# A projection pass in which the statistics of the next token block stand behind the third product group instead of the first

### Which function is being tuned?

```python
def rms_norm(x, g):
    xf = x.astype(jnp.float32)
    y = xf * lax.rsqrt(jnp.mean(xf * xf, axis=-1, keepdims=True) + RMS_EPS)
    return (y * g.astype(jnp.float32)).astype(x.dtype)
...
u = rms_norm(h, norm_mix_pre[l])
(q_n, kc_n, vc_n, ks_n, vs_n, kw_n, vw_n, g_n,
 q_s, k_s, v_s, gate_a, gate_b) = jnp.split(u @ w_in[l], IN_OFFSETS, axis=-1)
```

### What was edited?

In each block, `stat(tb + 1)` is issued on TensorE after the third product group (`p_ks`) and no longer after the first (`p_kcn`). Nothing else differs.

```diff
                             mm = PE.matmul(pp[:], WK[:, kc, 128 * i:128 * i + 128], u[:, kc, :], start=(kc == 0), stop=(kc == 7))
                         mm.then_inc(mm_done, 1)
-                        if i == 0 and tb + 1 < NB:
+                        if i == 2 and tb + 1 < NB:
                             stat(tb + 1)
                     if tb == 0:
                         PE.wait_ge(ww_in, 16)
```

### What did one profiled run look like?

The page is one execution under the profiler, slowest core; times in us unless marked ns, Lnnn a source line. Parts: engine busy times, 40 slices in busy tenths (PEclk is TensorE's granted clock), DMA queues, the critical chain, the costliest instruction groups (busy, mean ns, idle before and its releaser), DMA issues.

```text
span 2800.4 us, 48866 instructions; the slowest of 8 cores (2773.2 to 2800.4 us)
## 1 busy us (share of the span) xinstructions
PE 2653.3 (95%) x16114; PEld 1447.5 (52%) x16288; DVE 939.3 (34%) x2302; ACT 1702.5 (61%) x1892; POOL 87.4 (3%) x183
## 2 busy tenths in 40 slices
PE   6998898988999999999999999999979989999998
PEld 3554454423333333333333333333357878888887
DVE  4776672035543333123132130300013553223222
ACT  4544441135788888898898989799933442233222
POOL 0000000011000000000000000000000000000000
PEclk9999999968999999999999999999989999999999
DMA  8899877644332322212100000000153443011100
GB/s 224 238 254 229 236 216 186 153 78 76 64 56 49 50 46 44 39 24 41 35 9 16 9 14 9 6 5 5 68 202 96 129 159 121 31 35 43 46 16 31
DMA packets 218573, 237.05 MB, mean 85 GB/s; under 512 B 110544, under 2 KB 193616, under 8 KB 209216
## 3 DMA queue, kind: packets, MB, share of 16 engines
q1 hardware_dynamic: 189200, 169.91, 21.3%
q0 software_dynamic: 29056, 63.85, 12.1%
q10 hardware_dynamic: 80, 0.16, 0.0%
HBM read 223.22 MB, written 73.20 MB: 106 GB/s over the span
## 4 chain that ended last, share of the span: by engine, by line
PE 84%; DMA 5%; SPq 3%; DVE 3%; issue 2%; ACT 2%; DVEq 0%; POOL 0%; ACTq 0%; POOLq 0%
PE psS L1002 22%; PE psO L1021 19%; PE pG L1387 5%; PE psS L1004 5%; PE pZ L1410 4%; PE pU L1410 4%; PE pG L1301 4%; PE pU L1387 3%; PE p_v L598 3%; PE pZ L1326 2%; DMA xq<-xb 2%; PE pU L1313 2%; PE p_st L549 2%; PE psM L1047 1%; SPq L406 1%
## 5 line engine op out<-in xcount | busy, mean ns | idle before, releaser
L957 ACT ACTIVATE PT<-psS 128x1024 bf16<-128x1024 f32 x1216 | 1170.4, 1012 | 205.7 <-PE psS L1004 177.1
L1002 PE MATMUL psS<-QA,KT 127*128 127x512 bf16 (+1 forms) x2176 | 668.4, 379 | 3.3 <-ACT PT L957 1.8
L1021 PE MATMUL psO<-PT,VAf 128*128 128x512 bf16 x2092 | 630.1, 379 | 11.5 <-DVE OT L1135 4.9
L1135 DVE CAST OT<-psO 65x512 bf16<-65x512 f32 x128 | 87.9, 687 | 850.7 <-PE psO L1021 825.1
L1021 PEld LDWEIGHTS psO<-PT,VAf 128*128 128x128 bf16 x2176 | 209.7, 97 | 271.3 <-issue 23.4
L1002 PEld LDWEIGHTS psS<-QA,KT 127*128 127x128 bf16 (+1 forms) x2176 | 153.1, 96 | 353.0 <-issue 319.6
L497 DVE SCALAR_TENSOR_TENSOR uTw<-xq,gn,rs 128x512 bf16<-128x512 f32 x256 | 172.4, 746 | 129.4 <-ACT rs L462 129.4
L453 ACT ACTIVATE WQ<-xq 128x2048 bf16<-128x2048 f32 x64 | 120.9, 1909 | 93.7 <-DMA xq<-xb 92.1
L1576 DVE TENSOR_TENSOR GH<-yT 128x512 bf16<-128x512 bf16 x128 | 54.3, 424 | 316.6 <-ACT yT L1492 316.6
L1387 PE MATMUL pG<-u,W1m 128*128 128x256 bf16 x1376 | 158.6, 273 | 0.0
L1004 PE MATMUL psS<-uTw,ident 128*128 128x512 bf16 x365 | 145.3, 398 | 0.0
(11 more groups left out here) (215 smaller groups left out, 2892.8 us busy)
## 6 DMA issues: line engine op xcount, KB each, us to landing
xq<-xb SPq DMA_DIRECT2D x64, 1024.0 KB, 8.9
w_d<-w_m POOLq DMA_DIRECT2D x64, 256.0 KB, 4.5
xoE<-xT_own SPq DMA_DIRECT2D x8, 1024.0 KB, 5.7
W1m<-w_d POOLq DMA_DIRECT2D x2, 4096.0 KB, 23.8
ht_d<-xoE SPq DMA_DIRECT2D x8, 1024.0 KB, 5.9
KT<-w_d POOLq DMA_DIRECT2D x2, 4096.0 KB, 15.3
QA<-qn_d SPq DMA_DIRECT2D x88, 64.0 KB, 2.5
xoE<-ht_d SPq DMA_DIRECT2D x5, 1024.0 KB, 5.8
```

The lines of the kernel that those rows point to most:

```text
L957: ACT.activation(probs(ps, pi), psS[q % 2][:, 0:ps.width(pi), :].rearrange("p a c -> p (a c)"), AF.Exp).then_inc(exp_done, 1)
L1002: mm = PE.matmul(psS[q % 2][:, h2, :], lhsT, rhs, start=True, stop=not biased)
L1021: mm = PE.matmul(psO[ps.idx % 2][:], v, pr[:, h2 * 512:(h2 + 1) * 512], start=(i == 0), stop=(i == ps.n - 1))
L1135: DVE.tensor_copy(OT[ps.idx % NOT][0:65, :], psO[ps.idx % 2][0:65, :]).then_inc(evacuated, 1)
```

### How fast was the old version?

| what | before |
|---|---|
| time, median of 3 runs (lowest to highest) | 2983.31 us (2800.53 to 3008.33) |
| profiled execution: its own time | 2801.92 us |
| profiled execution: span of the slowest core (all cores) | 2800.4 us (2773.2 to 2800.4) |
| TensorE busy | 2653.3 us, 95% of the span |
| ScalarE busy | 1702.5 us, 61% |
| VectorE busy | 939.3 us, 34% |
| DMA, mean rate over the span | 85 GB/s |
| TensorE busy, granted clock, DMA share at 100 to 200 us | 99.53 us of 100, 1.00, 0.92 |
| the same at 200 to 300 us | 85.76 us of 100, 0.98, 0.90 |

### Did it help?

Change in run time: +4.6%.

The changed kernel took 2931.64 us (median of 4 executions, 2927.96 to 3123.9); beside it the kernel before took 2891.92 us (median of 4, 2799.82 to 3008.33). The ratio is 1.0465, with a 95% interval of 1.0435 to 1.0495: slower by 4.65%. The profiled execution took 2934.5 us, its slowest core 2932.9 us.

What follows compares the result with a forecast made beforehand. TensorE was taken to run nearly without gaps until about 200 us, so its new waits add kernel time. Waits of 92 us less some 30 taken in add 62 to 2802 us: 2864 us, range 2838 to 2898.

Steps and rivals of the forecast that it cites:

- Where the waits come from: Projection pass: statistics come 3.45 us later; short blocks' normalisation has no room, long blocks' accumulator copy only 0.98 us slack.
- 16 x 3.4 = 54 us: Short blocks: late normalised pieces make TensorE wait about 3.4 us before the next block's first group, 16 times.
- 15 x 2.5 = 37 us: Long blocks: VectorE's late accumulator copy makes TensorE wait about 2.5 us before the next first group, 15 times.
- the sum: Projection pass: both kinds of new TensorE wait together add 92 us, before earlier input waits are taken in.
- What it gave back: Projection pass, between some 200 and 340 us: of 41.8 us of statistics' input waits, some 30 are taken in.
- 62 us: Net time added to the profiled 2802 us, after some 30 of the 92 us are taken in.

### Why was the prediction wrong?

The main cause of the measured loss: the statistics' later place opened two long waits of TensorE in every pair of blocks and a short one, some 96 us in all, and these waits pulled TensorE's clock to its lower level for several microseconds in most pairs, which cost about 51 us more in the projection pass; only some 20 us of earlier input waits came back. Together that is, within 1 us, the 126 us that the pass lost; the kernel went from about 2800 to about 2930 us, by 4.65%.

- **Where the waits come from: right.** The prediction held that the short (even) block's chain from statistics to normalised input has no room, and that in the long (odd) block VectorE's copy of the accumulator's second use, behind the normalising in program order, would hold the next first group. Both stand in the waits after: 25.9 us as idle time for the normalised pieces in the paced group (the long block's first group, whose matmuls then come one by one, each as its piece is written), 32.4 us for that copy.
- **Their size: nearly right.** Forecast were 16 x 3.4 = 54 us and 15 x 2.5 = 37 us. Measured are 53 us (the first groups' 65.8 more, less 12.9 that went when TensorE was kept busy) and 33.1 us. Not in the sum was a third wait, 9.7 us (the second use of the accumulator waits for ScalarE's copy of the first use, which now comes behind the root).
- **The step that failed: the sum had no term for TensorE's clock.** It read each wait as lost time and took the matmuls behind it at the old 1.89 us for a group of eight. After the change a group that waits for nothing took up to 3.62 us, in a stretch with a granted clock of 0.50, that is 1.2 GHz in place of 2.4. Ahead of it TensorE had waited 2.16 us for the copy once and then up to 0.29 us ahead of each of the paced matmuls. With TensorE kept busy by extra matmuls in those two waits, and the waits as long as they were, the clock was 1.00 from 100 to 500 us, the pass ended 51.4 us sooner, and the kernel took about 2889 us in place of 2930. That is shown, and it is the larger part of the miss.
- **What it gave back: over-sized and counted twice.** The prediction added 18.5 us of waits for the squares and 23.3 us at the weight loads of the same statistics matmuls to 41.8 us, and expected 30 of it back. These are two views of one delay: a weight load and its matmul stand idle at the same moments for the same missing input. The pass before needed 375.7 us for 15 pairs of blocks (48.2 to 423.9 us), and 15 of its pairs without such a wait, of 23.52 us each, are 352.8, so all input waits in it were worth some 23 us. The statistics gave 19.8 back.
- **Sum, mended:** 62 us was forecast. The waits come to 96 in place of 92, the clock adds 51 where nothing stood, and the input gives 20 in place of 30.

The two long waits are not additive. With the statistics late in short blocks alone the pass ended 46.4 us later than before, in long blocks alone 31.9, together 78.3 (88 by the middle of all eight cores); with both it is 126.1. The larger part of the difference is clock: half clock behind the waits cost some 12 us with the one kind and 10 with the other, but 51 with both. Most of the rest is input waits: some 20 us came back in each of the three kernels, and so count twice in the sum of two. Taking only the copy's wait away from the changed kernel, by doing that copy earlier on VectorE, ended the pass 72.5 us sooner, though the wait was worth 34: 20 us of half clock behind it went, and 18 of the half clock behind the other wait, which stayed. So either wait alone lowers the clock in some pairs, and the two together do so in most. Why the same wait was followed by full speed in one block and by half speed in another was not tried and stays open.

The Trainium skill, page "TensorE: Matmul & The Clock Gate", section "HAM oscillation — how this bites in real kernels", describes a kernel whose matmul groups start at the lower clock after each wait for data, tile after tile; the trace here agrees (0.50 behind the waits in pair after pair, 0.85 on average). There the waits are for transfers, of some 3 to 5 us by the page; here they are for two other engines, none of them longer than 2.16 us, at a DMA share of 0.62 to 0.71.

### What carries over to other kernels?

Where one engine runs without gaps, moving a producer later on it pays only if the whole chain behind it has room, and that is read at two places: the last piece that arrives, and every copy queued behind the moved work that frees an accumulator. A new wait of TensorE can cost more than its idle time, so look whether the matmuls behind it keep their duration; to tell the two apart, fill the wait with matmuls that feed nothing. When two lines of a list of waits name a weight load and its matmul, count one of them.

### What did the runs show of the hardware?

After the change TensorE's clock fell to 0.50 in most pairs of blocks, although the longest single idle time in a pair was 2.16 us and TensorE was busy 87% of the time by the profile. With extra matmuls through the two long kinds of idle time it stood at 1.00 over 400 us. Short idle times were followed by the lower clock too: with the statistics late in short blocks alone, a row of eight matmuls with at most 0.29 us idle ahead of each was followed by matmuls at 0.50 in 10 of 16 cases. With only one kind of wait per pair the mean clock stayed at 0.95 to 0.98. Summed from 50 us to the end of the pass by the granted clock, TensorE stood at the lower level for 113 to 133 us on the eight cores with both waits, for 20 to 41 us with one, and not at all with the waits filled; before the change it was 3 to 21 us. The loss lies on the chain from one block to the next: a pair took 29.9 us with the waits filled and 34.1 us without.
